# A hybrid attention and RWKV-7 encoder layer: block inversion with the two heads one above the other

**Profile.** One profiled execution on the slowest core, in us unless ns is written; L12 is line 12 of the kernel. 1 busy time (PEld: TensorE's weight loads), 2 busy tenths in 40 slices (PEclk: granted clock), 3 DMA queues, 4 the chain that ended last, 5 costly groups with the idle time before them and its releaser, 6 DMA issues. The chain is left out here.

```text
span 954.0 us, 19616 instructions; the slowest of 8 cores (937.9 to 954.0 us)
## 1 busy us (share of the span) xinstructions
PE 854.0 (90%) x8006; PEld 777.0 (81%) x8006; DVE 543.8 (57%) x1086; ACT 391.6 (41%) x749; POOL 193.9 (20%) x401
## 2 busy tenths in 40 slices
PE   6999998998288977998999899899999799999995
PEld 5899987998255536888888788789999699999994
DVE  6833584777555127766644443246676866666443
ACT  5412352534312415565333223237445544444441
POOL 4311121122500341544433433000000200000001
PEclk9999997999669989999999789699999899999998
DMA  6514241442300111211121120313456266555551
GB/s 174 148 42 159 83 142 39 139 136 90 112 14 13 30 51 44 58 40 49 33 51 32 32 68 19 114 50 128 155 177 190 76 205 186 184 178 170 189 172 45
DMA packets 58389, 95.87 MB, mean 101 GB/s; under 512 B 27542, under 2 KB 34422, under 8 KB 58172
## 3 DMA queue, kind: packets, MB, share of 16 engines
q1 hardware_dynamic: 57916, 93.56, 32.1%
q0 software_dynamic: 384, 1.07, 0.4%
HBM read 81.35 MB, written 12.47 MB: 98 GB/s over the span
## 5 line engine op out<-in xcount | busy, mean ns | idle before, releaser
L87 PE MATMUL pr_u_ps<-pr_h_hi,pr_whi 128*128 128x258 f32 x456 | 135.7, 298 | 4.6 <-DVE pr_wlo L1148 2.8
L87 PE MATMUL fi_b<-en_h_hi,en_whi 128*128 128x256 f32 x448 | 129.0, 288 | 6.5 <-DVE en_h_lo L2541 5.5
L87 PE MATMUL pr_u_ps<-pr_h_lo,pr_whi 128*128 128x258 f32 x456 | 130.8, 287 | 0.0
L87 PE MATMUL pr_u_ps<-pr_h_hi,pr_wlo 128*128 128x258 f32 x456 | 130.7, 287 | 0.0
L197 DVE TENSOR_TENSOR en_wlo<-spare,en_whi 128x1024 fp32r<-128x1024 f32 (+1 forms) x100 | 119.3, 1197 | 17.6 <-ACT en_whi L192 14.5
L87 PE MATMUL fi_b<-en_h_hi,en_wlo 128*128 128x256 f32 x448 | 127.4, 284 | 0.0
L87 PE MATMUL fi_b<-en_h_lo,en_whi 128*128 128x256 f32 x448 | 127.3, 284 | 0.0
L192 ACT ACTIVATE en_whi<-spare 128x1024 fp32r<-128x1024 f32 (+1 forms) x100 | 102.8, 1031 | 23.0 <-PE fi_b L87 23.0
L87 PEld LDWEIGHTS pr_u_ps<-pr_h_hi,pr_whi 128*128 128x128 f32 x456 | 88.6, 194 | 7.5 <-DVE pr_wlo L1148 3.7
L87 PEld LDWEIGHTS fi_b<-en_h_hi,en_whi 128*128 128x128 f32 x448 | 86.4, 193 | 7.7 <-issue 6.9
L87 PEld LDWEIGHTS pr_u_ps<-pr_h_hi,pr_wlo 128*128 128x128 f32 x456 | 88.6, 194 | 0.7 <-issue 0.5
(11 more groups left out here) (348 smaller groups left out, 1959.8 us busy)
## 6 DMA issues: line engine op xcount, KB each, us to landing
spare<-w_rest SPq DMA_DIRECT2D x92, 512.0 KB, 4.3
pr_w<-w_in SPq DMA_DIRECT2D x21, 512.0 KB, 4.5
uT<-branches SPq DMA_DIRECT2D x9, 512.0 KB, 2.9
pp_work<-xT SPq DMA_DIRECT2D x16, 258.0 KB, 3.6
blocks_a<-rf_abk SPq DMA_DIRECT2D x12, 256.0 KB, 2.4
spare<-w_rest SPq DMA_DIRECT2D x8, 384.0 KB, 3.6
blocks_a<-rw_abk SPq DMA_DIRECT2D x8, 256.0 KB, 2.5
rf_abk<-uT SPq DMA_DIRECT2D x13, 128.0 KB, 2.6
```

The lines of the kernel that those rows point to most:

```text
L87: mm = pe.matmul(out, w[a](k), x[b](k), start=start and k == 0 and part == 0, stop=stop and k == kt - 1 and part == 2)
```

**Starting point.**

| what | value |
|---|---|
| median of 3 runs | 961.22 us (958.61 to 962.39) |
| profiled execution, span of its slowest core (7) | 954.0 us |
| spans of the 8 cores | 937.9 to 954.0 us, granted clock 0.935 to 0.953 |
| PE, DVE, ACT, POOL busy over the span | 854.0, 543.8, 391.6, 193.9 us |
| recurrence (products on `rw_INV`) | from 355.1 to 630.8 us |
| starts of the gathers of `rf_Zc` after the first | 396.12, 425.02, 452.70, 479.29, 505.76, 533.31, 560.73, 593.92 us |
| `rw_Zd` written by POOL for the same pairs, start | 399.35, 428.87, 456.01, 482.59, 509.05, 536.62, 566.05, 598.47 us |
| first turn of Zd on PE (L2187), same pairs | 406.10, 434.98, 462.55, 485.64, 510.45, 537.48, 571.80, 599.34 us |

**Task.**

```python
def rwkv7_scan(r, decay, k, v, a_vec, b_vec, reverse):
    def step(S, inp):
        r_t, w_t, k_t, v_t, a_t, b_t = inp
        sa = jnp.einsum('bhvk,bhk->bhv', S, a_t)
        S = S * w_t[:, :, None, :] + sa[..., None] * b_t[:, :, None, :] + v_t[..., None] * k_t[:, :, None, :]
        return S, jnp.einsum('bhvk,bhk->bhv', S, r_t)
    ...
def rwkv7_bidirectional(z, ...):
    ...
    for d, rev in enumerate((False, True)):
        y = y + rwkv7_scan(hs(r), hs(decay[:, :, d]), hs(k_dir[:, :, d]), hs(v), -kk, kk * hs(a[:, :, d]), rev)
    ...
def encoder_layer(x, ...):
    h = rms_norm(x, ln_mix_pre)
    u = h @ w_in
    attn = axial_gqa_attention(...)
    z = centred_shift_mix(u[..., OFF_R:OFF_GATE], shift_mu)
    rw = rwkv7_bidirectional(z, ...)
    ... # gates, w_branch, w_out, and a gated FFN
```

**Change tried.** In the levels, the two heads of a round stand one above the other (in the partition halves) where the two halves of a head stood before. Turning X and Zd then is a whole 128 x 128 transpose for each direction in place of four 64 x 64 products with the identity. Products go to alternating tiles in the last level too. One VectorE or ScalarE instruction covers both directions of a round, in two banks, where there was one for each. ScalarE writes Zd after both turning parts, and the diagonal blocks of Z in four copies a round from Zd. The gather from `blocks_z` is issued per head, eight DMAs for a pair of rounds in place of four.

```diff
--- before.py
+++ after.py
@@ send_solution @@
             sp.wait_ge(z_out, z_outs(m + 1))
             for rr in range(2):
                 for d in D2:
-                    src = blocks_z[m, d, rr].rearrange("h b (j i) -> (b j) h i", i=BLOCK)
-                    sp.dma_start(Zc_s[rr][:, 2 * d:2 * d + 2, :], src).then_inc(z_in, 16)
+                    for h in range(2):
+                        src = blocks_z[m, d, rr, h].rearrange("(q b) (j i) -> (b j) q i", q=2, i=BLOCK)
+                        sp.dma_start(Zc_s[rr][half(h), 2 * d:2 * d + 2, :], src).then_inc(z_in, 16)
...
@@ run: tiles @@
-            T = [[a.sb(f"T{i}{d}", [P, P]) for d in D2] for i in R2]
+            T = [a.sb(f"T{i}", [P, 2, P]) for i in R2]
...
-            INV = [[a.ps(f"INV{i}{d}") for d in D2] for i in R2]
+            INV = [a.ps(f"INV{i}", [P, 2 * 4 * P])[:, :].rearrange("p (b n) -> p b n", b=2) for i in R2]
+
+            T_PS = lambda i, q, d: INV[i][:, q, d * HD:(d + 1) * HD]
+            X_PS = lambda i, h, d: INV[i][:, h, P + d * HD:P + (d + 1) * HD]
+            Z_PS = lambda i, d: INV[i][:, d, 2 * P:3 * P]
+            by_half = lambda t: t.rearrange("p d (q n) -> p d q n", q=2)
+            sides = lambda t, at: t[:, :, at:at + P].rearrange("p b (d n) -> p d b n", d=2)
...
@@ act level @@
-                                if n == END - 1 and r >= SZ:
+                                act.wait_ge(pe_level.sem, pe_level.value(m, f"Z{n}_{i}"))
+                                act_level.done(act.activation(Zd[r % SZ][:, :, :], INV[i][:, :, 2 * P:3 * P], ACT.Copy), m, f"Z{n}_{i}")
+                        if part == "T" and n == END:
+
+                            for i in R2:
+                                r = 2 * m + i
+                                if r >= SZ:
                                     act.wait_ge(pe_scan.sem, pe_scan.value(r - SZ, "u_1"))
-                                for d in D2:
-                                    act.wait_ge(pe_level.sem, pe_level.value(m, f"Z{n}_{i}{d}"))
-                                    turned = INV[i][d][:, 2 * P:3 * P]
-                                    if n == END - 1:
-                                        for q in map(half, R2):
-                                            ins = act.activation(heads(Z[r % SZ][q, d, :])[:, :, q],
-                                                                 turned[q, :].rearrange("p (h n) -> p h n", h=2), ACT.Copy)
-                                    else:
-                                        ins = act.activation(Zd[r % SZ][:, d, :], turned, ACT.Copy)
-                                    act_level.done(ins, m, f"Z{n}_{i}{d}")
+                                act.wait_ge(act_level.sem, act_level.value(m, f"Z{n - 1}_{i}"))
+                                for h in R2:
+                                    for q in map(half, R2):
+                                        ins = act.activation(Z[r % SZ][q, :, head(h)][:, :, q], Zd[r % SZ][half(h), :, q], ACT.Copy)
+                                act_level.done(ins, m, f"last_{i}")
...
@@ dve level @@
-                            for d in D2:
-                                bank = INV[i][d]
-                                first, second = quarters(r, d)
-                                if part == "T" and n == END:
-                                    dve.wait_ge(pe_level.sem, pe_level.value(m, f"T{n}_{i}{d}"))
-                                    dve_level.done(dve.tensor_copy(T[i][d][second, 0:P], bank[second, 0:P]), m, f"T{n}_{i}{d}")
-                                elif part == "T":
-                                    if m == 0 and n == 0:
-                                        dve.wait_ge(tables_in, TABLES)
-                                    mask = level_s[:, direction(r, d), n, :].unsqueeze(1).broadcast_to([P, 2, HD])
-                                    by_head = lambda t: t.rearrange("p (h n) -> p h n", h=2)
-                                    dve.wait_ge(pe_level.sem, pe_level.value(m, f"T{n}_{i}{d}"))
-                                    dve_level.done(dve.tensor_tensor(by_head(T[i][d][:, :]), by_head(bank[:, 0:P]), mask, ALU.mult),
-                                                   m, f"T{n}_{i}{d}")
-                                if part == "X":
-                                    dve.wait_ge(pe_level.sem, pe_level.value(m, f"X{n}_{i}{d}"))
-                                    xs = X[r % SZ][:, d, :]
-                                    dve_level.done(dve.tensor_tensor(xs, bank[:, P:2 * P], xs, ALU.add), m, f"X{n}_{i}{d}")
-                                if part == "end":
-                                    dve.wait_ge(pe_level.sem, pe_level.value(m, f"Z{n}_{i}{d}"))
-                                    dve_level.done(dve.tensor_copy(
-                                        heads(Z[r % SZ][first, d, :])[:, :, second],
-                                        bank[first, 3 * P:4 * P].rearrange("p (h n) -> p h n", h=2)), m, f"Z{n}_{i}{d}")
+                            if part == "T":
+                                if m == 0 and n == 0 and i == 0:
+                                    dve.wait_ge(tables_in, TABLES)
+                                dve.wait_ge(pe_level.sem, pe_level.value(m, f"T{n}_{i}"))
+                                if n == END:
+                                    ins = dve.tensor_copy(T[i][:, :, 0:HD], INV[i][:, :, 0:HD])
+                                else:
+                                    mask = level_s[:, :, n, :] if own(r) else level_s[:, 0:1, n, :].broadcast_to([P, 2, HD])
+                                    ins = dve.tensor_tensor(by_half(T[i][:, :, :]), sides(INV[i], 0),
+                                                            mask.unsqueeze(2).broadcast_to([P, 2, 2, HD]), ALU.mult)
+                                dve_level.done(ins, m, f"T{n}_{i}")
+                            if part == "X":
+                                dve.wait_ge(pe_level.sem, pe_level.value(m, f"X{n}_{i}"))
+                                xs = X[r % SZ][:, :, :].rearrange("p d (h n) -> p d h n", h=2)
+                                dve_level.done(dve.tensor_tensor(xs, sides(INV[i], P), xs, ALU.add), m, f"X{n}_{i}")
+                            if part == "end":
+                                dve.wait_ge(pe_level.sem, pe_level.value(m, f"Z{n}_{i}"))
+                                dve.wait_ge(act_level.sem, act_level.value(m, f"last_{i}"))
+                                for d in D2:
+                                    first, second = quarters(r, d)
+                                    ins = dve.tensor_copy(heads(Z[r % SZ][first, d, :])[:, :, second],
+                                                          INV[i][first, :, P + d * HD:P + (d + 1) * HD])
+                                dve_level.done(ins, m, f"Z{n}_{i}")
...
@@ pe turn, level @@
-                                for h in range(2):
-                                    for q in map(half, R2):
-                                        mm = pe.matmul(FR[0][q, half(2 * d + h)], Zd[r % SZ][q, d, half(h)], id_s[q, q], start=True, stop=True)
+                                mm = pe.transpose(FR[0][:, head(d)], Zd[r % SZ][:, d, :], id_s[:, :])
                         pe_turn.done(mm, r, what)
 
                     def level(m, n, part):
                         done = lambda ins, name: pe_level.done(ins, m, name)
                         for i in R2:
                             r = 2 * m + i
-                            for d in D2:
-                                xs = lambda h: X[r % SZ][:, d, half(h)]
-                                zs = lambda h: Zd[r % SZ][:, d, half(h)]
-                                tile, bank = T[i][d], INV[i][d]
-                                first, second = quarters(r, d)
-                                if part == "T":
-                                    if n:
-                                        pe.wait_ge(act_level.sem, act_level.value(m, f"Z{n - 1}_{i}{d}"))
-                                    elif d == 0:
-                                        pe.wait_ge(act_turn.sem, act_turn.value(r, "X"))
-                                        if m:
-                                            pe.wait_ge(dve_level.sem, dve_level.whole(m))
-                                    for h in range(2):
-                                        if n == END:
-                                            mm = pe.matmul(bank[second, half(h)], ab(r, d, h)[first, second],
-                                                           xs(h)[first, :], start=True, stop=True)
-                                            continue
-                                        for q in map(half, R2):
-                                            mm = pe.matmul(bank[q, half(h)], ab(r, d, h)[q, q], xs(h)[q, :], start=True, stop=True)
-                                    done(mm, f"T{n}_{i}{d}")
-                                if part == "X":
```

(83 more changed lines are left out.)

**Predicted.** The prediction took the loop of sync queue, DMAs and GpSimd's solve to set the recurrence's pace: 961 + 13 (added issues) - 6 (both ends) = 968 us, stated as 967 us for slack in early pairs, range 952 to 977.

**Outcome.** New time over old: 1.0244, so slower.

The changed kernel is slower: the ratio to the kernel before is 1.0244, with a 95% interval of 1.0192 to 1.0296, about 23 us on 961 us. (The median of its four runs, 991.36 us, holds two disturbed ones, which the ratio leaves out, as every ratio here does and the medians do not; the undisturbed ones took 979.36 and 983.70 us.) The profiled span went from 954.0 to 977.6 us. All of it was lost in the recurrence: from the first to the last product on `rw_INV` a core took 267.7 us before and 293.3 us after (medians of the eight cores), and it begins at the same time, at 355.8 and 356.0 us. The time of such a stretch is taken from the start of its first product to the start of its last.

What follows compares the result with a forecast made beforehand.

Steps and rivals of the forecast that it cites:

- Which loop paces: Chunk recurrence: sync queue, DMAs and GpSimd's solve seem to set the pace, never waiting for TensorE; gathers recur every 25 to 33 us.
- The price of an issue: Sync queue: eight gathers instead of four, about 0.45 us each, 1.7 us more a lap, about 13 us over eight laps.
- TensorE's give-back at the two ends: Recurrence ends: earlier first fronts give back about 3 us, the last pair, which follows its Zd, about 3 us.
- the 2.5 us a pair of rounds: TensorE in the recurrence: transposes save about 1.6 us, alternating tiles 0.5 to 1 us; 25 us over ten pairs.
- The strongest way to a faster kernel: Early pairs: TensorE still paces, added issues hide, half its 25 us comes through, 949 us; faster by over 0.5% 0.22.

**Why the prediction was right in direction and too low in size.**

**The cause.** The kernel lost its 23 us because the change cuts each gather of the solved 16 x 16 blocks in two: eight DMAs for a pair of rounds in place of four, each to one half of the partitions. Cut so in the kernel before, and with nothing else changed, the gathers gave a ratio of 1.0303 (1.0256 to 1.0351), and the recurrence's products took 293.9 us from first to last, as in the changed kernel (293.3; before 267.7). The changed kernel with only the four old gathers took 957.0 us, a ratio of 0.9973 (0.9940 to 1.0006); it reads the blocks in the wrong order, so it shows a time and is no kernel to use.

**Which loop paces: right.** The prediction said that the sync queue, the DMAs and GpSimd's solve form a loop of their own that TensorE has to wait for, and that more issues in it lengthen every lap. (Its 25 to 33 us between gathers are 26.5 to 33.2 on the core it read.) Measured over seven laps of that loop, from one pair's gathers to the next, a lap grew by 3.2 us, and TensorE's waits for the solved blocks from 4.7 to 12.5 us by core to 27.1 to 40.5. The Trainium skill, DMA: Bandwidth & Descriptors, "Rules for kernel authors", advises one transfer over 128 partitions instead of two to disjoint halves; its reason is that both halves use the same DMA engines. The runs agree with the advice (ratio 1.0303 for the halves alone); the cost here was seen in the issue time of the queue, and the page's reason was not put to the test.

**The price of an issue: the step that failed.** The prediction priced the four added DMAs at about 0.45 us each, as their neighbours on the queue cost, 1.7 us a lap and about 13 us over eight laps (8 x 1.7 is 13.6). The eight took mostly 5.0 to 5.2 us against 1.91, which is 0.64 us each and 3.2 us a lap. Over eight laps the difference is 8 x 1.5 = 12 us. The price held for another cut: eight gathers by head, each over all 128 partitions, took 3.65 us, and the kernel before with them 973.32 us, a ratio of 1.0146 (1.0117 to 1.0175), 14 us, close to the prediction's 13. The term was thus right for a count and wrong for this shape.

**TensorE's give-back at the two ends: not seen.** The prediction took off 6 us for the ends of the recurrence, where TensorE was thought to pace. TensorE's parts shrank (a turning part from 1.15 to 0.66 us), and by more than the 2.5 us a pair of rounds that the prediction gave them: the T and X parts of the first levels, which it left out, went from 1.15 to 0.74 us each, and the rows add up to about 4 us a pair, an estimate. Yet with the old gathers in place the recurrence took 270.4 us against 267.7 before, and the time fell by 2.6 us, at most 5.8 by its interval. With eight split gathers the recurrence took 293.3 us in the changed kernel and 293.9 in the one before; their ratios, 1.0244 and 1.0303, differ by 6 us within their intervals, so from this side a give-back of 6 us is not excluded. The 12 us and the 6 us together are about the 18 us between the forecast 967 us and the 985 us that the ratio gives (1.0244 x 961.2 us).

**Where TensorE's saving went.** Part of it turned into waits: with four gathers TensorE waited 10.3 to 17.1 us for the solved blocks (4.7 to 12.5 before), and short waits for VectorE and ScalarE grew as well. Part was given back by the clock: an X part of 32 records took 0.74 us at a granted clock of 1.00 and 1.19 us at 0.50, as long as the 1.15 us of the old form at full clock. Between 360 and 610 us the granted clock fell from a median of 0.955 to 0.84, with eight gathers and with four alike, while the kernel before with the eight split gathers kept 0.93. With the loop shortened (the store of a pair's first front issued ahead of the gathers), the changed kernel (four gathers) ran at 0.895 and took 947.42 us; with each transpose then preceded by a full product that does the same, 26 us of added work at full clock, it ran at 0.96 and took 943.82 us, ratios 0.9830 (0.9730 to 0.9930) and 0.9864 (0.9808 to 0.9921). Of the 26 us, TensorE's busy time between 360 and 610 us shows 8.6 (210.3 to 218.9 us, medians), taken out of time in which it had stood still; the rest was made up by the clock (an estimate from these medians). So work of this kind, hardly seen when added, could bring little when removed. The Trainium skill, TensorE: Matmul & The Clock Gate, "Part 1: The HAM clock gate", says that a monitor of TensorE's recent activity decides between 1.2 and 2.4 GHz. By that rule a stage in which TensorE is made less busy between its hand-offs can lose clock, and the trace agrees: fewer records in the window (2460 in place of 3314 on core 2) and a clock of 0.84 in place of 0.95.

**The strongest way to a faster kernel, not seen.** The prediction gave 949 us if the added issues hid in the early pairs, where TensorE came to the turn after the solved blocks were ready. Little of them hid: the blocks, whose writing began 8 to 11 us ahead of their turn in the early pairs of one core, are begun only about 1 us ahead of it now, and the queue's laps grew by 2.4 to 2.7 us in the early pairs and by 2.8 to 4.2 in the later ones. With the store of a pair's first front issued ahead of the gathers the kernel before took 954.34 us, a ratio of 0.9881 (0.9733 to 1.0029), and its recurrence 259.7 us in place of 267.7, so the two loops of the kernel before were close to each other, and shortening one alone gave little, not clear of noise in the time.

Open: why a DMA to 64 partitions with two runs each takes 0.64 us to issue when one to 128 partitions with two runs takes 0.48; it was measured here, not explained. How the lost saving divides between waits and clock was estimated only with the early store, not in the changed kernel itself, and whether the joined hand-offs (one instruction and one wait for both directions) lengthened the waits was not tested. Nor do the repeats tell whether the clock fell because TensorE had less to do or because transposes stood where products had been: they were products.

**What to carry to other kernels.**

When a layout change looks free, follow it to the DMA that fills the new layout: a gather that falls apart into halves is paid in every lap of the loop that issues it, and its issue time must be read for its own shape, not taken from its neighbours on the queue. Ahead of shortening an engine, find the loop that its buffers wait for; here the queue was back to back from gather to store while TensorE was 90% busy over the span. And where TensorE works in short bursts between hand-offs, look at its waits and at the granted clock of the stage after taking work away, since a saving can come back as either.

**What the runs showed of the hardware.**

The issue of a DMA on the sync queue had a price by shape: four gathers over 128 partitions of two runs of 16 elements 1.91 us, eight over 128 partitions of one run 3.65 us, eight over 64 partitions of two runs 5.09 us, all with the same bytes in total. And 120 added full f32 products, 240 records of about 0.11 us each at full clock, left the time of a kernel where it was within its intervals (947.42 and 943.82 us, ratios 0.9830 and 0.9864), with the granted clock up from 0.895 to 0.96. The same 32 records of 64 x 64 f32 products took 0.74 us at a granted clock of 1.00 and 1.19 us at 0.50.
